# Six panels of the first projection by contraction chunk instead of four, in seven banks

**Profiler page.** How to read it: one execution, slowest core, us unless ns; L and a number is a source line. 1 busy time by engine, 2 the same in 40 slices (tenths; PEclk the granted TensorE clock), 3 DMA queues, 4 the chain that set the end, 5 groups by cost and what they waited for, 6 DMA issues and landing times.

```text
span 573.8 us, 8809 instructions; the slowest of 8 cores (571.0 to 573.8 us)
## 1 busy us (share of the span) xinstructions
PE 562.0 (98%) x3432; PEld 524.4 (91%) x3432; DVE 402.9 (70%) x585; ACT 296.8 (52%) x422; POOL 37.5 (7%) x50
## 2 busy tenths in 40 slices
PE   8998999999999999999999999999999999999995
PEld 7997999999999999999999999979998887888884
DVE  3698865677696666664455554498788758999983
ACT  5712332224455555554333333385667658888871
POOL 0000000025200000000011111160000000000001
PEclk9999999999999999999999999999999999999999
DMA  8983233344444444444444444499955547999971
GB/s 209 332 283 113 94 127 111 111 146 147 148 147 146 148 156 160 153 150 156 150 147 148 147 147 147 147 289 334 322 181 185 181 147 247 321 342 326 324 272 37
DMA packets 31577, 108.74 MB, mean 190 GB/s; under 512 B 3632, under 2 KB 5168, under 8 KB 31536
## 3 DMA queue, kind: packets, MB, share of 16 engines
q1 hardware_dynamic: 31536, 108.19, 56.7%
HBM read 107.65 MB, written 0.52 MB: 189 GB/s over the span
## 4 chain that ended last, share of the span: by engine, by line
PE 87%; DVE 7%; DMA 2%; SPq 2%; issue 1%; ACT 1%; DVEq 0%; ACTq 0%
PE bank L479 18%; PE bank L480 18%; PE bank L483 18%; PE bank L488 7%; PE bank L490 7%; PE bank L489 7%; DVE w_lo L1021 2%; PE bank L670 2%; DMA w_raw<-weights 2%; PE score_banks L479 1%; PE score_banks L483 1%; PE score_banks L480 1%; PE bank L672 1%; SPq L437 1%; PE score_banks L632 1%
## 5 line engine op out<-in xcount | busy, mean ns | idle before, releaser
L1021 DVE TENSOR_TENSOR w_lo<-w_raw,w_hi 128x1024 fp32r<-128x1024 f32 x171 | 208.8, 1243 | 33.4 <-ACT w_hi L814 30.9
L814 ACT CAST w_hi<-w_raw 128x1024 fp32r<-128x1024 f32 x171 | 173.8, 1045 | 25.7 <-PE bank L483 16.6
L479 PE MATMUL bank<-xn_hi,w_hi 128*128 128x320 f32 (+1 forms) x368 | 117.5, 319 | 2.1 <-DVE w_lo L1021 1.4
L480 PE MATMUL bank<-xn_hi,w_lo 128*128 128x320 f32 (+1 forms) x368 | 116.9, 318 | 0.0
L483 PE MATMUL bank<-xn_lo,w_hi 128*128 128x320 f32 (+1 forms) x368 | 116.9, 318 | 0.0
L479 PE MATMUL bank<-z_hi,w_hi 128*128 128x320 f32 x320 | 98.9, 309 | 0.0
L480 PE MATMUL bank<-z_hi,w_lo 128*128 128x320 f32 x320 | 98.9, 309 | 0.0
L483 PE MATMUL bank<-z_lo,w_hi 128*128 128x320 f32 x320 | 98.9, 309 | 0.0
L479 PEld LDWEIGHTS bank<-xn_hi,w_hi 128*128 128x128 f32 x368 | 69.1, 188 | 4.5 <-DVE w_lo L1021 2.7
L480 PEld LDWEIGHTS bank<-xn_hi,w_lo 128*128 128x128 f32 x368 | 69.1, 188 | 0.9
L483 PEld LDWEIGHTS bank<-xn_lo,w_hi 128*128 128x128 f32 x368 | 69.1, 188 | 0.9
(11 more groups left out here) (219 smaller groups left out, 924.7 us busy)
## 6 DMA issues: line engine op xcount, KB each, us to landing
w_raw<-weights SPq DMA_DIRECT2D x171, 512.0 KB, 4.0
h_raw<-weights SPq DMA_DIRECT2D x15, 512.0 KB, 8.0
xq_raw<-weights SPq DMA_DIRECT2D x10, 512.0 KB, 9.3
w_raw<-weights SPq DMA_DIRECT2D x8, 256.0 KB, 8.2
h<-x_t SPq DMA_DIRECT2D x8, 224.0 KB, 8.3
gfin<-gain_final SPq DMA_DIRECT2D x1, 512.0 KB, 13.2
out_q<-final SPq DMA_DIRECT2D x2, 192.0 KB, 2.1
far_dist<-dist SPq DMA_DIRECT2D x1, 320.0 KB, 7.1
```

Of the source, the lines that this page charges most:

```text
L479: pe.matmul(out, w_hi[:, hi_slot(p), w], hi[:, k, cols], start=begins, stop=False)
L480: pe.matmul(out, panel_lo(p)[:, w], hi[:, k, cols], start=False, stop=False)
L814: act.copy(w_hi[:, hi_slot(p), :], panel_raw(p)).then_inc(hi_done, 1)
L1021: dve.tensor_tensor(panel_lo(p), panel_raw(p), w_hi[:, hi_slot(p), :].bitcast(F32), ALU.subtract).then_inc(lo_done, 1)
```

**Timings so far.**

- device time, median of 3: 576.51 us (576.15 to 576.6)
- the profiled execution, own time: 575.58 us
- its span, slowest core: 573.8 us (cores 571.0 to 573.8)
- PE busy: 562.0 us, 98%
- DVE / ACT busy: 402.9 us (70%) / 296.8 us (52%)
- PE busy in 0 to 10 us / 40 to 50 / 50 to 75: 8.09 of 10 / 9.37 of 10 / 23.57 of 25
- granted clock in every stretch to 150 us: 1.00
- DVE adds the squares (L1079): 25.65 to 30.2 us
- DVE computes the root (L1031 to L1049): 37.01 to 43.55 us

**Task.**

```python
def rmsnorm(x, g):
    return x * lax.rsqrt(jnp.mean(x * x, axis=-1, keepdims=True) + EPS) * g

def short_conv_mixer(h, w_in, conv_w, w_out):
    b, c, u = jnp.split(h @ w_in, 3, axis=-1)          # 1024 -> 3 * 1024
    up = jnp.pad(c * u, ((0, 0), (CONV_WIDTH - 1, 0), (0, 0)))
    conv = sum(conv_w[k] * up[:, CONV_WIDTH - 1 - k: CONV_WIDTH - 1 - k + S] for k in range(3))
    return (b * conv) @ w_out

h = h + short_conv_mixer(rmsnorm(h, norm_mix[0]), w_a_in[0], conv_w[0], w_a_out[0])
h = h + jnp.square(jax.nn.relu(rmsnorm(h, norm_mlp[0]) @ w_up[0])) @ w_down[0]
...
```

**Change tried.** Six panels are laid out by chunk in a tensor of their own, `first`; it comes with x in pieces that end after chunks 1, 2, 3, 4, 6 and 8. Their upper parts lie in `early_hi`, in the area where z lies later, so the ring `w_hi` is not used by them; their raw and lower parts fill the first six places of the ring. The stage has seven banks. The sum of squares is multiplied after chunk 5 (k == `SUMS_AT`) of the early loop; VectorE adds the squares within its loop over the chunks, makes three lower parts (p = 6 to 8), computes the root, and evicts every panel with the norm. Lower parts 9 to 12 follow after n = 0 to 3, and from 13 on after n = p - 5 (before: n = p - 4).

```diff
-EARLY, FIRST_BANKS = 4, 6
+EARLY, FIRST_BANKS = 6, 7
+PIECES = (0, 1, 2, 3, 4, 6, KC)
-AHEAD = EARLY + HI_RING
+AHEAD, LEAD, LEADS = EARLY + 3, 4, LOOK + 1
+SUMS_AT = KC - 3
+def part_after(n):
+    if n < LEAD:
+        return AHEAD + n
+    p = n + LEADS
+    return p if AHEAD + LEAD <= p < OUT0 + LOOK else None
...
+        x_sq, at = place("x_sq", [KC, COLS], F32, z_area)
+        early_hi, early_end = place("early_hi", [KC, EARLY * P], F32R, at)
...
-            if u < U_OUT and n < 2:
-                return score_banks[:, n * HALF:(n + 1) * HALF]
+            if u < U_OUT and n in (0, 1, FIRST_BANKS - 1):
+                return (score_banks if n < 2 else turn_banks)[:, n % 2 * HALF:(n % 2 + 1) * HALF]
...
-            for k in range(KC):
-                load_x([k])
-                load_half(k // 2, k % 2, raw_ready if k % 2 else half_ready)
+            for n, (begin, end) in enumerate(zip(PIECES, PIECES[1:])):
+                chunks = h[:, begin:end, :].rearrange("p a b -> p (a b)")
+                sp.dma_start(chunks, x_t[:, begin * COLS:end * COLS]).then_inc(x_ready[n], 16)
+                cols = slice(begin * EARLY * P, end * EARLY * P)
+                sp.dma_start(early_raw[:, cols], first[:, cols]).then_inc(early_ready[n], 16)
...
             for k in range(KC):
-                pe.wait_ge(hi_done if k % 2 else half_hi, k // 2 + 1)
+                pe.wait_ge(early_hi_done, k + 1)
                 pe.wait_ge(xhi_done, k + 1)
                 for n in range(EARLY):
...
+                if k == SUMS_AT:
+                    sums_of_squares(0)
             for n in range(EARLY, 3 * KC):
...
-                if n == EARLY:
-                    sums_of_squares(0)
...
             # ScalarE
             for k in range(KC):
-                x_hi([k])
-                ... first_hi(k // 2, k % 2, ...)        # 128x512
+                if k in PIECES:
+                    act.wait_ge(x_ready[piece(k)], 16)
+                gained(xn_hi[:, k, :], h[:, k, :], MIX0, k).then_inc(xhi_done, 1)
+                if k in PIECES:
+                    act.wait_ge(early_ready[piece(k)], 16)
+                cols = slice(k * EARLY * P, (k + 1) * EARLY * P)
+                act.copy(early_hi[:, k, :], early_raw[:, cols]).then_inc(early_hi_done, 1)
                 act.activation(x_sq[:, k, :], h[:, k, :], ACT.Square).then_inc(x_squared, 1)
...
             # VectorE
             for k in range(KC):
-                x_lo([k])
-                ... first_lo(k // 2, k % 2, ...)
-            lo_part(EARLY)
-            for k in range(1, KC):
-                ... sq_sum += x_sq[:, k, :]
-            lo_part(EARLY + 1)
+                dve.wait_ge(xhi_done, k + 1)
+                gained_lo(xn_lo[:, k, :], h[:, k, :], MIX0, k, xn_hi[:, k, :]).then_inc(xn_ready, 1)
+                cols = slice(k * EARLY * P, (k + 1) * EARLY * P)
+                dve.wait_ge(early_hi_done, k + 1)
+                dve.tensor_tensor(early_lo[:, cols], early_raw[:, cols], early_hi[:, k, :].bitcast(F32),
+                                  ALU.subtract).then_inc(early_lo_done, 1)
+                if k >= 2:
+                    step(add_squares(k - 1))
+            add_squares(KC - 1).then_inc(sq_ready, 1)
+            for p in range(EARLY, AHEAD):
+                lo_part(p)
+            inverse_rms(0)
             for n in range(3 * KC):
...
-                if n == 0:
-                    dve.tensor_copy(tmp2[:, :], sums[:, 0:COLS]).then_inc(dve_freed, 1)
-                    dve.wait_ge(*freed(u))
-                elif part == 0:
+                if part == 0:
                     dve.tensor_tensor(tmp2[:, :], sums[:, 0:COLS], rstd2[:, :], ALU.mult).then_inc(dve_freed, 1)
...
-                    if j == 0:
-                        dve.tensor_tensor(tmp2[:, :], tmp2[:, :], sums[:, 0:COLS], ALU.mult).then_inc(dve_freed, 1)
-                        for p in range(EARLY + 2, AHEAD):
-                            lo_part(p)
-                        dve.wait_ge(*freed(u))
-                        inverse_rms(0)
-                        dve.wait_ge(panel_done, IN0 + n + 2)
-                        evict_gate(u + 1)
...
-                if n + LOOK >= AHEAD:
-                    lo_part(IN0 + n + LOOK)
+                if part_after(n) is not None:
+                    lo_part(part_after(n))
```

More of the change, by code:

```diff
@@ L190, in add, with yoco_core @@
         return 1
-def yoco_core(nc, x_t, weights, consts, dist, gain_final, ident, out_q):
+def yoco_core(nc, x_t, first, weights, consts, dist, gain_final, ident, out_q):
     ctx = ExitStack()
@@ L216, in yoco_core @@
         z_area = x_end
+        x_sq, at = place("x_sq", [KC, COLS], F32, z_area)
+        early_hi, early_end = place("early_hi", [KC, EARLY * P], F32R, at)
         z_hi, at = place("z_hi", [FC, MAIN], F32R, z_area)
+        assert early_end <= at
         z_lo_area = at
@@ L222, in yoco_core @@
         w_lo, at = place("w_lo", [RAW_RING, PANEL], F32R, ring_area)
+        early_raw, early_lo = (ap[:, 0:EARLY, :].rearrange("p a b -> p (a b)") for ap in (w_raw, w_lo))
         w_hi, at = place("w_hi", [HI_RING, PANEL], F32R, at)
@@ L247, in yoco_core @@
         scratch = z_lo_area + KC * MAIN * 4
-        x_sq, after_sq = place("x_sq", [KC, COLS], F32, z_area + KC * MAIN * 4)
-        assert after_sq <= z_lo_area
         cu, at = place("cu", [LAGS + HALO * FAR], F32, scratch)
@@ L308, in sem @@
             return ctx.enter_context(nc.semaphore(name))
-        half_ready = [sem(f"half_ready{n}") for n in range(EARLY)]
-        half_hi, half_lo = sem("half_hi"), sem("half_lo")
+        early_ready = [sem(f"early_ready{n}") for n in range(len(PIECES) - 1)]
+        early_hi_done, early_lo_done = sem("early_hi_done"), sem("early_lo_done")
         raw_ready = [sem(f"raw_ready{n}") for n in range(PLACES)]
-        x_ready = [sem(f"x_ready{n}") for n in range(KC)]
+        x_ready = [sem(f"x_ready{n}") for n in range(len(PIECES) - 1)]
         cst_ready, idn_ready, dist_ready, gfin_ready = (sem(n) for n in ("cst_ready", "idn_ready", "dist_ready",
@@ L367, in held @@
             if u < U_OUT + BANKS:
-                return max(t for t in range(U_OUT) if t % FIRST_BANKS >= 2 and t % FIRST_BANKS % BANKS == u % BANKS)
+                return max(t for t in range(U_OUT) if 2 <= t % FIRST_BANKS < FIRST_BANKS - 1
+                           and t % FIRST_BANKS % BANKS == u % BANKS)
             return u - BANKS
@@ L385, in landed, with parts, piece @@
             place, _, uses = places[p]
-            return raw_ready[place], 16 * uses
+            return raw_ready[place], 16 * (uses - (place < EARLY))
+        def parts(p):
+            return p + 1 - EARLY
+        def piece(k):
+            return next(n for n, end in enumerate(PIECES[1:]) if k < end)
         def hi_slot(p):
@@ L432, in load @@
                     sp.wait_ge(panel_done, before + 1)
[L433 to L441, removed]
-            sp.dma_start(cst[:, :], consts).then_inc(cst_ready, 16)
-            for k in range(KC):
-                load_x([k])
-                load_half(k // 2, k % 2, raw_ready if k % 2 else half_ready)
+                sp.dma_start(panel_raw(p), weights[p - EARLY]).then_inc(raw_ready[place], 16)
+            sp.dma_start(cst[:, :], consts).then_inc(cst_ready, 16)
+            for n, (begin, end) in enumerate(zip(PIECES, PIECES[1:])):
[3 more added lines that the diff above has]
+                sp.dma_start(early_raw[:, cols], first[:, cols]).then_inc(early_ready[n], 16)
             for p in range(EARLY, RAW_RING):
@@ L526, in early @@
             def early(k, n):
-                col = k % 2 * HALF + n * P
-                return k // 2, slice(col, col + P), MAIN if n % 3 == 2 else COLS
+                return slice(n * P, (n + 1) * P), bank(U_IN + n)[:, 0:MAIN if n % 3 == 2 else COLS]
             for k in range(KC):
-                pe.wait_ge(hi_done if k % 2 else half_hi, k // 2 + 1)
+                pe.wait_ge(early_hi_done, k + 1)
                 pe.wait_ge(xhi_done, k + 1)
                 for n in range(EARLY):
-                    p, w, width = early(k, n)
-                    pe.matmul(bank(U_IN + n)[:, 0:width], w_hi[:, p, w], xn_hi[:, k, 0:width], start=k == 0, stop=False)
+                    w, out = early(k, n)
+                    pe.matmul(out, early_hi[:, k, w], xn_hi[:, k, 0:out.shape[1]], start=k == 0, stop=False)
                 pe.wait_ge(xn_ready, k + 1)
                 for n in range(EARLY):
-                    p, w, width = early(k, n)
-                    pe.matmul(bank(U_IN + n)[:, 0:width], w_hi[:, p, w], xn_lo[:, k, 0:width], start=False, stop=False)
-                pe.wait_ge(lo_done if k % 2 else half_lo, k // 2 + 1)
+                    w, out = early(k, n)
+                    pe.matmul(out, early_hi[:, k, w], xn_lo[:, k, 0:out.shape[1]], start=False, stop=False)
+                pe.wait_ge(early_lo_done, k + 1)
                 for n in range(EARLY):
```

(64 more changed lines are left out.)

**Estimate beforehand.** The prediction took TensorE to bound the kernel, so only its waits could give time back: 2.5 us gained less 1.3 to 1.5 lost, net 1.1 to 1.3, giving 575.3 us, range 573.7 to 576.9.

**After the run.** About level: a run takes 0.26% more time than it did.

| | before | after |
|---|---|---|
| device time, all runs, median | 576.89 us (19 runs) | 577.29 us (19 runs) |
| ratio to the kernel before | | 1.0026 (95%: 1.0017 to 1.0035) |
| profiled execution: own time | 575.58 us | 576.89 us |
| its span, slowest core (all cores) | 573.8 us (571.0 to 573.8) | 575.1 us (571.5 to 575.1) |

The change made the kernel slower by 0.26%, some 1.5 us. (The ratio is taken over undisturbed runs; nearly half of the kernel before's 19 were disturbed ones of some 591 us and more, which lifts its plain median.) The prediction was 575.3 us, from 576.5 before.

What follows compares the result with a forecast made beforehand.

Steps and rivals of the forecast that it cites:

- The first piece comes some 0.3 us later: Start of the first stage: a chunk is 608 KB, not 480, at about 200 GB/s, so its first piece lands 0.3 us later.
- TensorE's work does not change and only its waits count: Whole kernel: TensorE bounds it, its matmul work stays the same, and only its waits, few in the first stage, can give time.
- The two waits of 0.63 and 1.43 us on VectorE vanish: First stage: waits for a held bank and a late lower part vanish, 2.1 us, about 2.5 with refilling of the pipeline.
- A chunk takes about 3.3 us: Early loop: with six panels a chunk takes TensorE about 3.3 us instead of 2.3, giving VectorE and ScalarE more slack.
- The second chunk makes TensorE wait 1.3 us, the piece of chunks 4 and 5 0.4: Early loop, weight delivery: second-chunk wait about 1.3 us for 0.9, and perhaps another 0.4 us at chunks 4 and 5.
- The sum of squares costs 0.5 us: Behind chunk 5: TensorE arrives about 28 us, last square added at 27 to 29; up to 1 us lost, 0.5 mean.
- The sum, 2.5 us gained and 1.3 to 1.5 lost: First stage in total: 2.5 us gained, 1.3 to 1.5 lost, net gain 1.1 to 1.3 us.
- The strongest way to the other side: 577.8 us: First stage: last pieces land late, the sum of squares holds TensorE 3 us, time 577.8 us; chance of slower 0.12.

**Why the prediction was wrong.**

The main cause of the slowdown is the first piece of weights. It lands 1.9 us later than before (7.99 us for 6.04 in the mean over the cores), and about half of that or more comes from how the change lays the first reads out in DRAM: with rows 24 KB apart for the weights and 14 KB for x. The layout alone, put into the kernel before, made it slower by 0.21% (0.11 to 0.31) with the weights 1.0 us later; taken out of the changed kernel, it brought them 1.3 us sooner and the ratio from 1.0026 (1.0017 to 1.0035) to 1.0005 (0.9994 to 1.0015). The rest, 0.7 us with contiguous rows and 0.9 with wide ones, goes with the larger first chunk. The size of the first transfer is only part of it: with wide rows and a first transfer of 256 KB as before, the other 128 KB right behind it, the weights landed at 7.62 us, between 7.07 and 7.99.

The books, in means over the eight cores of one profiled execution each, to the start of the second projection: first matmul 2.1 us later (8.87 for 6.77); 2.56 us more at 1.2 GHz, at half speed 1.3 us; and 2.1 us saved after the first matmul, since from there the stage took 108.41 us for 109.25 in spite of the clock. 2.1 + 1.3 - 2.1 = 1.3 us, and the start moved from 116.02 to 117.28.

Point by point:

- *The first piece comes some 0.3 us later.* This is the step that failed most: the weights landed 1.9 us later, and the first matmul, behind a cast that is longer too, started 2.1 us later. The 0.3 us was worked out from a rate, as if the first transfer had the engines for itself; even so, 128 KB at the 200 GB/s that the prediction used take 0.65 us. And it started from core 0, where the first weights came soonest of all cores (4.85 us; the mean was 6.04). In the changed kernel 1.26 MB had moved on the slowest core before the first 0.62 MB was complete. Since later transfers share the engines, when a piece lands is not a matter of its own bytes alone; with the later ones held back it landed at 6.25 us. And the layout of the rows, which the diff shows, was not looked at.
- *TensorE's work does not change and only its waits count.* True of the work; left out was the clock, a term put at nothing that measured 1.3 us. After the wait, seven of eight cores ran at 1.2 GHz for 3.4 us or more, where two did before; on the slowest core the first chunk took 4.99 us and the second 3.36. With a longer warm-up alone the lower clock was seen on two cores, and from the first matmul on the stage was 1.15 us shorter. The Trainium skill, in "TensorE: Matmul & The Clock Gate", Part 1, says that the clock has these two states and that recent activity of the array sets which is granted; the trace agrees, with 0.50 and 1.00.
- *The two waits of 0.63 and 1.43 us on VectorE vanish.* Right: no wait on VectorE is left in the stage on any core. But the 2.5 us was core 0's. The other cores waited less on VectorE before, and in the mean over the cores the saving after the first matmul was 2.1 us, the second chunk's wait among it.
- *A chunk takes about 3.3 us.* Right, 3.36 at the full clock.
- *The second chunk makes TensorE wait 1.3 us, the piece of chunks 4 and 5 0.4.* Neither did on any core: the only wait for weights is the first.
- *The sum of squares costs 0.5 us.* It cost nothing here, by the late start. VectorE has added the last square by 28.2 us, as forecast, but TensorE comes to it only at 31.65 on the slowest core, and not at 28, since it began later and at the lower clock. With contiguous pieces and an earlier start, three cores did wait for it, 0.2 to 0.8 us. Kernel after, core 5:

```profile
26.88 1.28 DVE L1057 TENSOR_TENSOR sq_sum<-sq_sum,x_sq 128x448 f32<-128x448 f32 x2
31.65 0.91 PE L511 MATMUL turn_banks<-sq_sum,ones 128*128 128x448 f32 x2
```

- *The sum, 2.5 us gained and 1.3 to 1.5 lost.* The losses named, 0.3, 0.4, 0.4 and 0.5 us, make 1.6, and what is left of 2.5 is 1.0 to 1.2 and not 1.1 to 1.3. That is small beside the miss.
- *The strongest way to the other side: 577.8 us.* The time was near that (577.3), the way another: not the last pieces were late but the first.

The 2.1 us saved after the first matmul are not all the change's. Part of them a late start saves by itself: on the two cores of the kernel before where the first weights came last (6.86 and 7.38 us), TensorE waited for nothing behind its first matmul. And the kernel before with the wide layout alone, starting 1.0 us later and with no more time at 1.2 GHz, took 107.89 us from the first matmul for 109.25, 1.4 us less. That leaves some 0.8 us (2.12 less 1.36) for the change itself at a start that late, an estimate from one execution of each. With the pieces contiguous and seventeen warm-up matmuls, the changed kernel takes 0.9979 (0.9963 to 0.9995) of the kernel before, and in the profiled execution its cores end within 0.6 us of each other. With the pieces contiguous alone it is 1.0005, and the longer warm-up was not tried in the kernel before, so how much of the 0.9979 the six panels earn stays open.

What else stays open is why wide rows delay the first reads. The rate up to the first weights was the same with wide and with contiguous rows (143 and 142 GB/s), but with wide ones 1.15 MB had moved by then and with contiguous ones 0.96 MB, so more of the later transfers got ahead of the first. x and the weights were laid out wide together each time and not tried apart: the first x was used at 4.7 us in both layouts of the changed kernel, but at 5.0 us for 4.5 in the kernel before. The landings are means over eight cores of one execution each; where the same delivery was run again with seventeen warm-up matmuls, they were 8.27 us for 7.99 with wide rows and 6.84 for 6.72 with contiguous ones. The times are over all runs.

**What to carry to other kernels.**

When the work of a start-up loop grows, look first at what its first instruction needs: the first piece should stay small and lie contiguous in DRAM. The pieces behind it could be larger here, for nobody waited for them, but they could not be held back: with the later transfers issued only after the first had landed, the kernel took 1.0041 of the time of the kernel before. Price a first landing from landings, on all cores and not on the best one, and count what is queued behind it. If the tensor engine has to wait for it, let the warm-up run on until it is there: the clock that is lost is paid for after the wait. And before a wait is counted as a gain, see whether it is still there on the cores that start late.

**What the runs showed of the hardware.**

- The same 384 KB in 128 rows landed at 6.72 us from one contiguous block, and at 7.99 us from rows 24 KB apart; 256 KB landed at 6.04 us from rows 4 KB apart and at 7.07 from rows 24 KB apart. The layout of x was changed with that of the weights.
- Transfers issued one after the other by one queue share the engines: 1.26 MB had moved before the first 0.62 MB was complete, and holding the later ones back brought the first piece from 7.99 to 6.25 us. The Trainium skill states in "DMA: Bandwidth & Descriptors", "Queues, rings and completion order", that a copy is split over the rings of up to 16 DMA engines, and that completion is not first in, first out for an issuing engine. The trace agrees in that later transfers had moved bytes while the first was incomplete; that a later one was complete before an earlier one, no run here shows.
- Between cores, the first weights land up to 2.5 us apart in one execution (4.85 to 7.38 us in the kernel before).
- A wait of TensorE of 1.8 us behind the warm-up left it at 2.4 GHz on one core of the changed kernel; behind waits of 2.1 to 3.6 us the others ran at 1.2 GHz for 3.4 us, one of them for 6.8. The length of the wait alone does not decide: with contiguous pieces a wait of 1.9 us was followed by 1.2 GHz, and with seventeen warm-up matmuls one of 2.4 us was not.
